# Turning the rotary halves with a TensorE product instead of a DMA copy, and giving the gate and output weights other slots

## The diff under test

1. Rotary: turned_h, filled by four DMA copies of 32 partitions for each tile, is gone. The table of cosines and sines gets 128 more columns, a matrix with entries 1, -1 and 0, and TensorE multiplies it by raw_h into two more PSUM banks behind each sum of squares; VectorE reads the sine product's operand from there. The sign moves from the sine table into the matrix. ScalarE's and VectorE's steps over the two rounds of four q tiles become loops.
2. Slots: gate_f takes slots 1 and 0 instead of 4 and 1, gate_s 4 and 0 instead of 0 and 4, four_out 1 and 4 instead of 1 and 0, w_o 0 and 1 instead of 4 and 1. The order of the loads and their waits change with it, and two more pieces of the first expert are loaded at the end of four_out.

```diff
-    gate_f = Fast("gate_f", ..., chunk_weight([4, 1]), ...
-    gate_f_ready = next_loads([4, 1])
+    gate_f = Fast("gate_f", ..., chunk_weight([1, 0]), ...
+    gate_f_ready = next_loads([1, 0])
-    gate_s_ready = next_loads([0, 4])
+    gate_s_ready = next_loads([4, 0])
-    four_out_ready = next_loads([1, 0])
+    four_out_ready = next_loads([1, 4])
-    w_o_ready = next_loads([4, 1])
+    w_o_ready = next_loads([0, 1])
...
-    rope = area("rope", [P, 2 * T2])
+    rope = area("rope", [P, 2 * T2 + P])
-    turned_h = [area(f"turned_h{i}", [P, 2, H2]) for i in range(2)]
+    turn = rope[:, 2 * T2:]
...
         def on_pe(self, pe, j, it):
...
             self.pe.done(last, f"sum{j}")
+            self.wait(self.dve, pe, "sin", j - 1, it)
+            for p in range(2):
+                last = pe.matmul(ps[:, 6 + p, 0:H2], turn, raw_h[j % 2][:, p], start=True, stop=True)
+            self.pe.done(last, f"turn{j}")
 
         def on_act(self, act, j, it):
...
-            self.wait(self.pe, act, "sum", j - 2, it)
+            self.wait(self.pe, act, "turn", j - 2, it)
...
-            self.dense.ev.after(act, f"tile{j}", it)
-            for q in range(4):
-                to, of = slice(q * TURN, (q + 1) * TURN), slice((q ^ 1) * TURN, ((q ^ 1) + 1) * TURN)
-                act.dma_start(turned_h[j % 2][to], raw_h[j % 2][of]).then_inc(turned_there[j % 2], 16)
...
-            dve.wait_ge(turned_there[j % 2], turned_first + 64 * ((self.first + it * self.n + j) // 2 + 1))
-            self.dve.done(dve.tensor_tensor(sin_h[:], turned_h[j % 2][:], sin_table, ALU.mult), f"sin{j}")
+            self.pe.after(dve, f"turn{j}", it)
+            self.dve.done(dve.tensor_tensor(sin_h[:], ps[:, 6:8, 0:H2], sin_table, ALU.mult), f"sin{j}")
...
-        ssd_out.pe.after(sp, f"p3_{PAIRS - 2}")
-        load_chunk(4, io["w_gf"], 0)
         late_dve.all(sp)
-        load_chunk(1, io["w_gf"], 1)
+        load_chunk(1, io["w_gf"], 0)
+        ssd_out.pe.after(sp, "p3_2")
+        load_chunk(4, io["w_gs"], 0)
         ssd_out.pe.all(sp)
-        load_chunk(0, io["w_gs"], 0)
+        load_chunk(0, io["w_gf"], 1)
         ssd_out.dve.all(sp)
         sp.dma_start(dft_seq[:], io["dft_seq"]).then_inc(s_dft_seq, 16)
         gate_f.pe.after(sp, "p4_1")
         gate_f.dve.after(sp, "s4_1")
-        load_chunk(4, io["w_gs"], 1)
+        load_chunk(1, io["w_four"], 0)
         gate_f.pe.all(sp)
-        load_chunk(1, io["w_four"], 0)
+        load_chunk(0, io["w_gs"], 1)
         gate_s.pe.after(sp, "p4_1")
         gate_s.dve.after(sp, "s4_1")
-        load_chunk(0, io["w_four"], 1)
+        load_chunk(4, io["w_four"], 1)
         gate_s.pe.all(sp)
-        load_chunk(4, io["w_o"], 0)
+        load_chunk(0, io["w_o"], 0)
...
         four_out.pe.all(sp)
-        for i in range(LOADS - 2, LOADS):
+        for i in range(GU_LOADS, LOADS):
             load_piece(i, 0)
         w_o.pe.after(sp, "p4_1")
         w_o.dve.after(sp, "s4_1")
-        for i in (0, 1, *range(GU_LOADS, LOADS - 2)):
+        for i in range(2):
             load_piece(i, 0)
...
+        pe.wait_ge(s_rope, 16)
         q_rot.pe.open(pe)
...
         q_rot.act.all(pe)
+        q_rot.dve.after(pe, f"sin{q_in.n - 1}", last_round)
         k_rot.on_pe(pe, 0, 0)
...
-        for it in range(q_in.rounds):
+        with rounds(dve, q_in.rounds) as it:
             for j in range(q_in.n):
                 q_rot.on_dve(dve, j, it)
```

More of the change, by code:

```diff
@@ L954, in program @@
     ssd_out_ready = next_loads(Y_SLOTS)
-    gate_f = Fast("gate_f", PAIRS, KD2, HT, chunk_weight([4, 1]), from_h, h_t, s_two, [0, 1], [2, 3], [4],
+    gate_f = Fast("gate_f", PAIRS, KD2, HT, chunk_weight([1, 0]), from_h, h_t, s_two, [0, 1], [2, 3], [4],
                   in_order(PAIRS, ["s1_0", "s2_0", "s3_0", "s4_0", "done11_0"],
@@ L958, in program @@
                   even_order(PAIRS, "first12", "first11", "first22", "gate22", "done21", "gate1"), even=True)
-    gate_f_ready = next_loads([4, 1])
-    gate_s = Fast("gate_s", PAIRS, KD2, HT, chunk_weight([0, 4]), from_h, h_t, s_one, [0, 1], [2, 3], [4],
+    gate_f_ready = next_loads([1, 0])
+    gate_s = Fast("gate_s", PAIRS, KD2, HT, chunk_weight([4, 0]), from_h, h_t, s_one, [0, 1], [2, 3], [4],
                   in_order(PAIRS, ["s1_0", "s2_0", "s3_0", "s4_0", "done11_0"],
@@ L963, in program @@
                   even_order(PAIRS, "first12", "first11", "first22", "gate22", "done21", "gate1"), even=True)
-    gate_s_ready = next_loads([0, 4])
-    four_out = Fast("four_out", PAIRS, KD2, HT, chunk_weight([1, 0]), lambda c, l, k: quarter_k(f2T, c, l, k),
+    gate_s_ready = next_loads([4, 0])
+    four_out = Fast("four_out", PAIRS, KD2, HT, chunk_weight([1, 4]), lambda c, l, k: quarter_k(f2T, c, l, k),
                     [f2_t[0][:], f2_t[1][:], quarter(f2T, 0, 1), f2_t[2][:]], s_two, [5, 6], [2, 3], [7],
@@ L971, in program @@
                     in_order(PAIRS, ["first11_0", "first11_1"], ("first12", 0), ("first11", 1), ("first22", 0)), early=["p1_0", "p1_1", "p2_0", "p5_0"])
-    four_out_ready = next_loads([1, 0])
-    w_o = Fast("w_o", PAIRS, KD2, HT, chunk_weight([4, 1]), lambda c, l, k: quarter_k(mixT, c, l, k),
+    four_out_ready = next_loads([1, 4])
+    w_o = Fast("w_o", PAIRS, KD2, HT, chunk_weight([0, 1]), lambda c, l, k: quarter_k(mixT, c, l, k),
                [mix_t[0][:], mix_t[1][:], quarter(mixT, 0, 1), mix_t[2][:]], s_one, [0, 1], [2, 3], [4],
@@ L1215, in program @@
     sin_table = rope[:, T2:2 * T2].rearrange("p (a c) -> p a c", a=2)
-    turned_there, turned_first = s_x, 16
-    TURN = P // 4
+    turn = rope[:, 2 * T2:]
     s_rope = sem("s_rope")
@@ L1223, in program, with __init__ @@
     class Rotary:
-        def __init__(self, name, dense, n, weight, dst, first):
-            self.dense, self.n, self.weight, self.dst, self.first = dense, n, weight, dst, first
+        def __init__(self, name, dense, n, weight, dst):
+            self.dense, self.n, self.weight, self.dst = dense, n, weight, dst
             rng = range(n)
-            self.pe = Steps(sem(f"{name}_pe"), [f"sum{j}" for j in rng], dense.rounds, ahead=True)
+            self.pe = Steps(sem(f"{name}_pe"), [s for j in rng for s in (f"sum{j}", f"turn{j}")], dense.rounds, ahead=True)
             self.act = Steps(sem(f"{name}_act"), [s for j in rng for s in (f"square{j}", f"root{j}")], dense.rounds, ahead=True)
@@ L1279, in program @@
     q_rot = Rotary("q_rot", q_in, 4, prm[:, PRM["qk_norm"].start:PRM["qk_norm"].start + 1],
-                   lambda it, j: attn_flat[:, (4 * it + j) * T2:(4 * it + j + 1) * T2].rearrange("p (a c) -> p a c", a=2), 0)
+                   lambda it, j: attn_flat[:, bass.ds(it * (4 * T2) + j * T2, T2)].rearrange("p (a c) -> p a c", a=2))
     k_rot = Rotary("k_rot", kv_in, NKV, prm[:, PRM["qk_norm"].start + 1:PRM["qk_norm"].start + 2],
-                   lambda it, j: kT[:, j, :].rearrange("p (a c) -> p a c", a=2), 4 * q_in.rounds)
+                   lambda it, j: kT[:, j, :].rearrange("p (a c) -> p a c", a=2))
     v_pe = Steps(sem("v_pe"), ["turned0", "turned1"])
@@ L2159, in _ @@
         k_rot.act.open(act)
-        for it in range(q_in.rounds):
+        with rounds(act, q_in.rounds) as it:
             for j in range(q_in.n):
@@ L2164, in _ @@
         for j in range(NKV):
-            q_rot.pe.after(act, f"sum{2 + j}", last_round)
+            q_rot.pe.after(act, f"turn{2 + j}", last_round)
             q_rot.dve.after(act, f"out{2 + j}", last_round)
@@ L4459, in shape_constants @@
     angle = np.concatenate([inv[:, None] * row, inv[:, None] * row, inv[:, None] * col, inv[:, None] * col], 0)
-    sign = np.where(np.arange(P) // pairs % 2, 1, -1).astype(f)
-    rope = np.concatenate([np.cos(angle), sign[:, None] * np.sin(angle)], 1)
+    rope = np.concatenate([np.cos(angle), np.sin(angle)], 1)
+    turn = np.zeros((P, P), f)
+    for base in (0, 2 * pairs):
+        for i in range(pairs):
+            turn[base + pairs + i, base + i] = -1
+            turn[base + i, base + pairs + i] = 1
     return {"cst": cst, "dft_seq": np.ascontiguousarray(dft_seq).astype(f), "dft_dim": dft_dim.astype(f),
-            "rope": rope.astype(f)}
+            "rope": np.concatenate([rope, turn], 1).astype(f)}
 def by_channel(v, tiles):
```

## The computation

```python
# first block, behind the state-space branch
y_ssd = rmsnorm(y * jax.nn.silu(z), ssd_norm_w[layer]) @ w_ssd_out[layer]
...
y_four = u @ w_four_out[layer]
gate_f = jax.nn.sigmoid(p[..., OFF_GF:OFF_GS])
gate_s = jax.nn.sigmoid(p[..., OFF_GS:IN_COLS])
mix = (gate_f * y_four + gate_s * y_ssd) @ w_o[layer]
...
# second block
def rotate_half_axis(xh, cos, sin):
    c = cos[None, :, None, :]
    s = sin[None, :, None, :]
    x1, x2 = xh[..., :ROPE_PAIRS], xh[..., ROPE_PAIRS:]
    return jnp.concatenate([x1 * c - x2 * s, x2 * c + x1 * s], axis=-1)
...
q = apply_axial_rope(rmsnorm_2(q, q_norm_g[l]), tabs)   # 8 heads of 128
k = apply_axial_rope(rmsnorm_2(k, k_norm_g[l]), tabs)   # 2 heads of 128
```

## Baseline

| | |
|---|---|
| median of three runs | 3004.18 us |
| lowest and highest | 3003.16 and 3008.1 us |
| time of the profiled execution | 3003.16 us |
| its span | 3001.3 us |
| mean granted clock of TensorE | 0.969 |
| TensorE busy (products) | 2811.6 us, 94% of the span |
| VectorE busy | 1423.3 us, 47% |
| ScalarE busy | 853.8 us, 28% |
| GpSimd busy | 355.9 us, 12% |
| chain that ended last | PE 80%, DMA 9%, DVE 4%, ACT 3%, issue 2%, POOL 1% |

### Its profile

How to read it: one execution, slowest core, us unless ns; L and a number is a source line. 1 busy time by engine, 2 the same in 40 slices (tenths; PEclk the granted TensorE clock), 3 DMA queues, 4 the chain that set the end, 5 groups by cost and what they waited for, 6 DMA issues and landing times.

```text
span 3001.3 us, 41615 instructions
## 1 busy us (share of the span) xinstructions
PE 2811.6 (94%) x15208; PEld 1771.2 (59%) x15209; DVE 1423.3 (47%) x2352; ACT 853.8 (28%) x1682; POOL 355.9 (12%) x291
## 2 busy tenths in 40 slices
PE   8999999999999978888989897888999999999999
PEld 5665656788888322222323232225877888888887
DVE  5768677776455211112121221124674788555451
ACT  4546364621212211111211121112243544211100
POOL 0101010451001000000000000002113544000000
PEclk9999999999999988999999998898999999999999
DMA  5424425446124899989898989998230221122111
GB/s 228 161 105 131 147 109 200 162 160 247 57 86 171 355 407 399 408 320 402 314 403 360 373 326 410 411 409 328 86 123 17 93 81 71 70 85 85 62 65 60
DMA packets 137444, 636.70 MB, mean 212 GB/s; under 512 B 13232, under 2 KB 56112, under 8 KB 74608
## 3 DMA queue, kind: packets, MB, share of 16 engines
q1 hardware_dynamic: 113136, 579.42, 49.2%
q10 hardware_dynamic: 18688, 36.81, 3.5%
q0 software_dynamic: 5504, 18.88, 1.9%
HBM read 593.82 MB, written 36.44 MB: 210 GB/s over the span
## 4 chain that ended last, share of the span: by engine, by line
PE 80%; DMA 9%; DVE 4%; ACT 3%; issue 2%; POOL 1%; SPq 0%; ACTq 0%; DVEq 0%; POOLq 0%
PE ps L344 30%; PE ps L2874 17%; PE ps L2854 9%; PE ps L2394 9%; DMA slot<-in_w_exp 8%; PE ps L279 2%; PE ps L2541 2%; PE ps L2550 2%; PE ps L3107 1%; PE ps L3090 1%; PE ps L2845 1%; DMA w_modT<-in_w_modT 1%; PE ps L2333 1%; ACT decay L1885 1%; PE ps L2840 1%
## 5 line engine op out<-in xcount | busy, mean ns | idle before, releaser
L2874 PE MATMUL ps<-slot,xT_blk 128*32 128x512 f32 (+1 forms) x3328 | 614.8, 636 | 139.3 <-DMA slot<-in_w_exp 138.8
L2874 PEld LDWEIGHTS ps<-slot,xT_blk 128*32 128x32 f32 (+1 forms) x3328 | 158.9, 127 | 499.2 <-issue 307.0
L2854 PE MATMUL ps<-slot,aT 128*32 128x256 f32 (+1 forms) x2528 | 287.0, 454 | 0.0
L3882 DVE MEMSET b_there<- 128x1 f32 x52 | 3.1, 59 | 495.6 <-DMA b_few<-in_b_gu 483.1
L2854 PEld LDWEIGHTS ps<-slot,aT 128*32 128x32 f32 (+1 forms) x2528 | 111.2, 119 | 184.4 <-issue 153.2
L3886 DVE TENSOR_TENSOR gate<-ps,b_row 128x256 f32<-128x256 f32 (+1 forms) x52 | 29.0, 558 | 343.3 <-PE ps L2874 343.3
L344 PE MATMUL ps<-in_t,in_s 128*128 128x264 f32 x528 | 124.8, 386 | 0.5 <-DVE in_s L435 0.5
L2541 PE MATMUL ps<-hT,slot 128*128 128x512 f32 x256 | 120.5, 603 | 2.2 <-ACT zT L1830 2.1
L2057 ACT ACTIVATE y_row<-ps 128x512 f32<-128x512 f32 (+1 forms) x52 | 25.5, 490 | 333.6 <-PE ps L2854 333.6
L2394 PE MATMUL ps<-h_sum,w_sum 128*128 128x384 f32 (+1 forms) x384 | 120.1, 459 | 0.0
L344 PEld LDWEIGHTS ps<-in_t,in_s 128*128 128x128 f32 x528 | 100.2, 190 | 18.0 <-DVE in_s L435 0.9
(11 more groups left out here) (595 smaller groups left out, 5165.2 us busy)
## 6 DMA issues: line engine op xcount, KB each, us to landing
slot<-in_w_exp SPq DMA_DIRECT2D x384, 1024.0 KB, 11.5
in_w<-in_w_ffn SPq DMA_DIRECT2D x22, 1024.0 KB, 4.8
expert_rows<-zero SPq DMA_DIRECT2D x4, 4608.0 KB, 24.1
slot<-in_w_xbc SPq DMA_DIRECT2D x8, 2048.0 KB, 8.7
sum_here<-sum_rows ACTq DMA_DIRECT2D x32, 512.0 KB, 3.7
w_modT<-in_w_modT SPq DMA_DIRECT2D x16, 1024.0 KB, 4.9
rnn_w<-in_w_rnn SPq DMA_DIRECT2D x16, 1024.0 KB, 4.8
out_w<-in_w_ffn_out SPq DMA_DIRECT2D x8, 1408.0 KB, 8.1
```

Of the source, the lines that this page charges most:

```text
L2854: last = pe.matmul(ps[j * rows:(j + 1) * rows, Y_BANK_OF[s], 0:width], aT[s][:, 2 * half + c, tile * rows:(tile + 1) * rows], slot[4 + k / ...
L2874: last = pe.matmul(GATE_PS[s][tile * rows:(tile + 1) * rows, half, :], xT_blk[:, k, first:first + rows], slot[piece // 4][:, at:at + 512], ...
```

## A guess before measuring

The prediction took TensorE to be the bound where the change acts. Its terms summed as 3004.2 + 8.9 + 2.5 = 3015.6 us; it took 3015.2 us, with a range of 3010.0 to 3019.5 us.

## On the chip

Run time went up by 0.53%.

The changed kernel takes 3018.52 us (median of 6 runs, 3017.24 to 3020.66) beside 3003.67 us for the kernel before in the same comparison. The ratio on record is 1.0053, with a 95% interval of 1.0043 to 1.0063: slower by 15.9 us, or 12.9 to 18.9 us. It is not the quotient of these two medians of six, which is 1.0049 (14.9 us); the 26 times on record of the changed kernel have a median of 3019.3 us. The profiled execution took 3019.28 us, with a span of 3017.4 us and a granted clock of 0.967.

What follows compares the result with a forecast made beforehand.

Steps and rivals of the forecast that it cites:

- TensorE bounds the rotary stage, so taking out the DMA copies of the swapped quarters frees nothing.: Rotary stage: TensorE busy 89.84 of 91.00 us, VectorE never waited for the copies, so removing them frees nothing.
- The added products, which swap the quarters on TensorE, cost 0.89 us for each of ten tiles, 8.9 us.: Rotary stage: new products turning raw_h, all on TensorE's path, add 0.89 us for each of ten tiles, 8.9 us.
- The new wait for VectorE's sine product, and the loops on ScalarE and VectorE, cost nothing.: Rotary stage: a round becomes 8.9 us and VectorE needs about 6.3 us, so wait and loops cost nothing.
- The first gate_f chunk, issued only after the late sums, stalls TensorE for 2.5 us.: Start of gate_f: chunk lands at about 716.7 us, TensorE stalls about 2.3 us, taken as 2.5 us.
- The later chunks and the expert pieces are worth nothing.: Loads after gate_f's first chunk, and reordered expert pieces: they land well ahead of use, worth nothing.
- The strongest way to end not slower: First chunk in time, short waits after 2200 us mostly removed: about 3006 us; chance within 0.2% 0.10, faster 0.03.

## Review

### Why the prediction had the right direction and too small a size

The changed kernel is slower by 15.9 us (ratio 1.0053, 1.0043 to 1.0063), and 11.0 us were forecast (the terms, 8.9 and 2.5 us, add up to 11.4; 0.4 us was taken off without a reason). The main cause of the loss is 8.9 us of added products on TensorE in the rotary stage; the second is a late weight chunk at the start of gate_f, worth 6.6 us (3.9 to 9.3) by itself. The second was forecast as 2.5 us, and there the prediction failed: it priced the wait alone, from one execution, and put the lower clock behind it at nothing. The median of six, 3018.52 us, lies in the forecast range of 3010.0 to 3019.5 us, but the ratio on the 3004.2 us that the forecast starts from gives 3020.1 us, just above it.

**TensorE bounds the rotary stage, so taking out the DMA copies of the swapped quarters frees nothing.** Right. With the added products alone, and the copies left in, the kernel took 1.0032 of the time before (1.0021 to 1.0043); with the whole rotary part alone 1.0029 (1.0017 to 1.0041). In both traces, and in that of the changed kernel, the stage from the first q product to the attention's first is 107.7 us, and 98.8 us in the kernel before.

**The added products, which swap the quarters on TensorE, cost 0.89 us for each of ten tiles, 8.9 us.** Right. The round of a tile went from 8.01 to 8.90 us, with the four new product instructions at 0.89 us in it.

**The new wait for VectorE's sine product, and the loops on ScalarE and VectorE, cost nothing.** Right. With the rotary part of the change alone TensorE waited once in the stage, 1.2 us for the first raw_h, the copy that ScalarE makes of a tile, as before the change.

**The first gate_f chunk, issued only after the late sums, stalls TensorE for 2.5 us.** This is the step that failed. The wait was there, but the term was too small. The late sums are VectorE's work beside ssd_out, the product ahead of gate_f. Delaying that single load, with all slots as they were, gave a ratio of 1.0021 (1.0012 to 1.0030), and the new slots and load order without the rotary change 1.0022 (1.0013 to 1.0031), which is 6.3 us (3.6 to 9.0) and 6.6 us (3.9 to 9.3). In the changed kernel's own trace it is 4.6 us, of which 2.79 us is the wait, close to the forecast. Two things were left out:

- *The room between the end of the late sums and the end of ssd_out was read from one execution.* In the profile before, the load that waits for the late sums was issued 4.9 us ahead of the start of ssd_out's last product (709.3 and 714.2 us), and in the changed kernel it was 4.8 us (711.35 and 716.1); with the added products alone it was 4.0 us (711.1 and 715.1). With the rotary part alone it was 3.7 us (712.8 and 716.5), with the slots and loads alone 3.7 us (710.9 and 714.6), with the one load moved 3.3 us (711.6 and 714.9). In the last three TensorE had stood for 1.18, 0.88 and 0.92 us ahead of ssd_out's last 16 products until VectorE had done an addition that it does right behind the late sums; in the others it had not. So where VectorE came late it set both moments, and the room was the smaller one; where TensorE came later than VectorE, there was more. The wait was 2.79 us in the changed kernel, and 3.56 us with slots and loads alone and 3.75 us with the one load moved. That TensorE waits for VectorE in one execution and not in another doesn't come from the slots, since it did so with the rotary part alone; what decides it stays open.
- *The clock.* With that idle time TensorE's granted clock fell from 1.00 to 0.50 (2.4 to 1.2 GHz), and the first 16 products took 5.38 us in the changed kernel, 6.67 us with slots and loads alone and 6.72 us with the one load moved, instead of 3.62 us: another 1.8 to 3.1 us. When 14 products whose results nobody reads filled the idle time, with slots and loads changed as before, the chunk was as late, but the clock stayed at 1.00 and the 16 products took 3.72 us; the kernel then took 1.0014 (1.0005 to 1.0022) instead of 1.0022 (1.0013 to 1.0031). The Trainium skill says on its page "TensorE: Matmul & The Clock Gate", section "What's actually happening", that a monitor sets TensorE's clock by how busy it has been, at either 1.2 or 2.4 GHz, and that the number of slow products differs from run to run. The traces agree on the levels, 0.50 and 1.00. The loss was 1.8 us in one execution and 3.1 us in another, but of two different kernels, and with a longer wait in the second, so they don't show that it differs for one kernel.

**The later chunks and the expert pieces are worth nothing.** Right as far as the times can tell: the single delayed load cost as much as all the new slots and loads (1.0021 and 1.0022). Of these chunks none shows among TensorE's waits, and its waits for the experts' weights are 138.6 us in the changed kernel and 138.8 us before.

**The strongest way to end not slower**, with the chunk in time and later waits removed by the earlier end of the other engines' work, didn't come about. TensorE starts the attention at 2215.0 us and the span ends at 3017.4 us, 802.4 us; before the change it was 802.3 us (2199.0 to 3001.3). The traces of the experiments have 802.4 to 804.1 us.

The slots and loads by themselves lost 6.6 us and the rotary part 8.7 us, together 15.3 us, which is what the whole change lost (12.9 to 18.9 us). By the trace of the changed kernel alone the sum is 8.9 + 4.6 = 13.5 us. The two spans also differ ahead of both places: TensorE began ssd_out at 616.5 us there and at 614.0 us before. With the rotary part alone it was 614.1 us and with slots and loads alone 613.8 us, so neither part shows as the cause of it. A difference of spans of two single executions (16.1 us) therefore proves less than the rounds do.

### What to carry to other kernels

Here a DMA copy beside a bound engine cost nothing, and the same work moved to that engine was paid in full: 0.89 us for each of ten tiles, which was its instructions' time. When a load gets a later trigger, take the room between trigger and need from more than one execution if two engines can set them. Then look whether TensorE's clock falls with the wait: the slower products here cost 0.6 to 0.9 of the wait again. Products without use in the idle time kept the clock up here, and the kernel still lost 4.2 us, since the chunk was as late.

### What the runs showed of the hardware

Idle times of 2.79, 3.56 and 3.75 us at the start of gate_f came with a granted clock of 0.50; the two longer ones had another of 0.88 and 0.92 us not long ahead of them. A gap of 1.2 us ahead of the first sum in the rotary stage left the clock at 1.00, and so did 0.48 us at the start of gate_f, in the kernel whose idle time was filled.

The trace with the one load moved has a fourth case, in a place that no edit touched. TensorE stood for 1.97 us until 2106.1 us, behind two gaps of 0.43 and 0.23 us, and its clock was 0.50 from 2108 to 2110 us; the first eight products of the q tiles took 3.32 us, and 2.02 us in the kernel before. In the trace with the idle time filled a gap of 1.62 us at that place left the clock at 1.00.

The fall need not come within the idle time. With the slots and loads alone the clock was 0.50 before the products began, and nearly all 16 ran at it. In the changed kernel it fell about a microsecond after they had begun, and part of them ran at it.
